# Narrowed last rounds of a triangular inverse, and earlier fetches for the output projection and the FFN, in a hybrid decoder layer on eight cores

## The diff under test

Three parts. (1) The matmuls of the inverse's rounds 5 and 6 run only on the blocks of the power that are not zero, and so do the operations that read their results; a new GpSimd step `tc` copies `R` after round 5 into `Tt`, and round 6 adds to one quarter of `Tt` only. The planner's durations are set anew. (2) `xr` has five buffers; blocks 0 to 2 and the norm weights `w2r` are asked for when the last attention head begins, block 3 after the last score, block 4 after the last mix. (3) The FFN's weight pairs 9 and 10 of pass 0 (`wup0b`) are asked for in the last head too, and no longer in the output projection. Buffers change places so that these tiles do not lie over the attention's.

```diff
+    NXR = 5
+    xr = bufs(ph, "xr", NXR - 1, [128, D], F32)
...
+    xr.append(sb(ph, "xr_last", [128, D], F32))
...
-        step(("q", c, 5), "pe", 1400, a, ready, banks=[("core", [("re", c, 5)]), ("core", [("le", c, 5)])])
-        step(("re", c, 5), "dve", 690, a, [("q", c, 5)])
-        step(("le", c, 5), "act", 600, a, [("q", c, 5)])
-        step(("q", c, 6), "pe", 800, a + 0.2, [("re", c, 5), ("le", c, 5), ("V", c - 3)], banks=[("core", [("re", c, 6)])])
-        step(("re", c, 6), "dve", 690, a + 0.2, [("q", c, 6), ("V", c - 3)])
+        step(("q", c, 5), "pe", 1100, a, ready, banks=[("core", [("re", c, 5)]), ("core", [("le", c, 5)])])
+        step(("re", c, 5), "dve", 550, a, [("q", c, 5)])
+        step(("le", c, 5), "act", 390, a, [("q", c, 5)])
+        step(("tc", c), "pool", 1200, a + 0.2, [("re", c, 5), ("V", c - 3)])
+        step(("q", c, 6), "pe", 450, a + 0.2, [("re", c, 5), ("le", c, 5)], banks=[("core", [("re", c, 6)])])
+        step(("re", c, 6), "dve", 420, a + 0.2, [("q", c, 6), ("tc", c)])
...
-        else:
+        elif r == 0:
             for h in range(4):
-                ins = P.matmul(core_bank("q", c, r)[:, hs(h)], lhsT=L[:, hs(h)], rhs=M4[:, h, 0 if r == 0 else 1, :], start=True, stop=True)
-        if r < 6:
+                P.matmul(core_bank("q", c, 0)[:, hs(h)], lhsT=L[:, hs(h)], rhs=M4[:, h, 0, :], start=True, stop=True)
+        elif r == 5:
             for h in range(4):
-                ins = P.matmul(core_bank("q", c, r, i=2 if 1 <= r <= 4 else 1)[:, hs(h)], lhsT=M4[:, h, 0, :], rhs=L[:, hs(h)], start=True, stop=True)
+                P.matmul(core_bank("q", c, 5)[0:96, h * 96:(h + 1) * 96], lhsT=L[:, h * 128:h * 128 + 96], rhs=M4[:, h, 1, 32:128], start=True, stop=True)
+            for h in range(4):
+                ins = P.matmul(core_bank("q", c, 5, i=1)[0:64, h * 64:(h + 1) * 64], lhsT=M4[:, h, 0, 64:128], rhs=L[:, h * 128:h * 128 + 64], start=True, stop=True)
+        else:
+            for h in range(4):
+                ins = P.matmul(core_bank("q", c, 6)[0:64, h * 64:(h + 1) * 64], lhsT=L[64:128, h * 128:h * 128 + 64], rhs=M4[64:128, h, 1, 64:128], start=True, stop=True)
...
+        if r == 5:
+            signal(A.activation(out=heads(Lt[c % 3][:])[64:128, :, 0:64], in_=core_bank("q", c, 5, i=1)[0:64, 0:256].rearrange("p (h t) -> p h t", h=4), func=AF.Copy), "le", c, 5)
...
-            signal(V.tensor_tensor(out=heads(Tt[c % 3][:]), in0=heads(core_bank("q", c, 6)[:, :]), in1=r_of(c), op=ALU.add), "re", c, 6)
+            R = r_of(c)[0:96, :, 32:128]
+            signal(V.tensor_tensor(out=R, in0=core_bank("q", c, 5)[0:96, 0:384].rearrange("p (h t) -> p h t", h=4), in1=R, op=ALU.add), "re", c, 5)
+        else:
+            V.wait_ge(*done("tc", c))
+            signal(V.tensor_tensor(out=heads(Tt[c % 3][:])[0:64, :, 64:128], in0=core_bank("q", c, 6)[0:64, 0:256].rearrange("p (h t) -> p h t", h=4), in1=r_of(c)[0:64, :, 64:128], op=ALU.add), "re", c, 6)
...
+    def pool_tc(c):
+        G.wait_ge(*done("re", c, 5))
+        if c >= 3:
+            G.wait_ge(*done("V", c - 3))
+        signal(G.tensor_copy(out=heads(Tt[c % 3][:]), in_=r_of(c)), "tc", c)
...
         for g in range(NG):
+            if g == NG - 4:
+                G.wait_ge(at_pe.sem, at_pe.at["S", last_of_head[2]])
+                pool_wup(wup0b, 9, 2, 0, wup0b_in)
             pool_sq(g)
-        G.wait_ge(o_dve.sem, o_dve.at["res", NOB - 8, 1])
-        pool_wup(wup0b, 9, 2, 0, wup0b_in)
...
+    def sp_xr(ob):
+        t0 = OB0 * 128 + 126 if ob == 0 else (OB0 + ob) * 128
+        SP.dma_start(out=xr[ob % NXR][rows(ob), :], in_=xl[t0:(OB0 + ob + 1) * 128, :]).then_inc(xr_in[ob % NXR], 16)
...
-        SP.wait_ge(at_pe.sem, at_pe.at[LAST_V])
-        for ob in OBS:
-            if ob == 2:
-                SP.dma_start(out=w2r[:], in_=nw_d[1:2, :].partition_broadcast(128)).then_inc(w2_in, 16)
-            if ob >= 3:
-                SP.wait_ge(o_dve.sem, o_dve.at["res", ob - 3, 1])
...
-            if ob >= 3:
-                sp_keep_h(ob - 2)
-                sp_hT(ob - 2)
+        SP.wait_ge(at_pe.sem, at_pe.at["S", last_of_head[2]])
+        for ob in range(3):
+            sp_xr(ob)
+        SP.dma_start(out=w2r[:], in_=nw_d[1:2, :].partition_broadcast(128)).then_inc(w2_in, 16)
+        SP.wait_ge(at_pe.sem, at_pe.at["S", NP - 1])
+        sp_xr(3)
+        SP.wait_ge(at_dve.sem, at_dve.at["mix", LAST_G])
+        sp_xr(4)
+        for ob in range(1, NOB - 2):
+            if ob + 2 >= NXR:
+                SP.wait_ge(o_dve.sem, o_dve.at["res", ob + 2 - NXR, 1])
+                sp_xr(ob + 2)
+            sp_keep_h(ob)
+            sp_hT(ob)
```

More of the change, by code:

```diff
@@ L314, in build_program @@
     HTW = HT0 + 2048
+    NXR = 5
+    ph = contextlib.ExitStack()
+    xr = bufs(ph, "xr", NXR - 1, [128, D], F32)
+    w2r = sb(ph, "w2r", [128, D], F32)
+    hsq = sb(ph, "hsq", [128, D], BF16)
+    ph.close()
+    Wd = sb(fh, "Wd", [128, 11 * 1024], BF16)
+    wup0b = sb(fh, "wup0b", [128, 2 * 2048], BF16)
     hnT = sb(fh, "hnT", [128, 8 * HTW], BF16)
@@ L317, in build_program @@
     hts = bufs(fh, "ht", 3, [128, D], F32)
-    wup0b = sb(fh, "wup0b", [128, 2 * 2048], BF16)
+    hr = hts
     hss = bufs(fh, "hss", 3, [128, 4], F32)
+    uacc = [bufs(fh, "uacc%d" % a, 2, [128, 384], F32) for a in range(3)]
+    sgt = bufs(fh, "sg", 2, [128, 384], F32)
+    actT = [bufs(fh, "act0", 11, [128, 384], BF16)]
     ph = contextlib.ExitStack()
[L322 to L325, removed]
+    xr.append(sb(ph, "xr_last", [128, D], F32))
     hn = bufs(ph, "hn", 2, [128, D], BF16)
@@ L329, in build_program @@
     ph.close()
[L330 to L333, removed]
+    actT.append(bufs(fh, "act1", 11, [128, 384], BF16))
     rs_.close()
@@ L631, in build_program @@
     g_last[0] = -1
+    last_of_head = {hp: max(p for p, (g, kb) in enumerate(pairs) if groups[g][0] == hp) for hp in range(4)}
     first_of_7 = min(p for p, (g, kb) in enumerate(pairs) if kb >= 28 or groups[g][1] >= 1536)
@@ L717, in build_program @@
     w2_in = sem("w2_in")
-    xr_in = [sem("xr_in%d" % i) for i in range(3)]
+    xr_in = [sem("xr_in%d" % i) for i in range(NXR)]
     hr_out = [sem("hr_out%d" % i) for i in range(3)]
@@ L947, in pe_q @@
                 P.matmul(core_bank("q", c, r, i=h // 2)[:, h % 2 * 256:(h % 2 + 1) * 256], lhsT=L[:, hs(h)], rhs=mr[:, h * 256:(h + 1) * 256], start=True, stop=True)
+        elif r == 0:
[4 more added lines that the diff above has]
+                P.matmul(core_bank("q", c, 5)[0:96, h * 96:(h + 1) * 96], lhsT=L[:, h * 128:h * 128 + 96], rhs=M4[:, h, 1, 32:128], start=True, stop=True)
+            for h in range(4):
+                ins = P.matmul(core_bank("q", c, 5, i=1)[0:64, h * 64:(h + 1) * 64], lhsT=M4[:, h, 0, 64:128], rhs=L[:, h * 128:h * 128 + 64], start=True, stop=True)
         else:
             for h in range(4):
-                ins = P.matmul(core_bank("q", c, r)[:, hs(h)], lhsT=L[:, hs(h)], rhs=M4[:, h, 0 if r == 0 else 1, :], start=True, stop=True)
-        if r < 6:
+                ins = P.matmul(core_bank("q", c, 6)[0:64, h * 64:(h + 1) * 64], lhsT=L[64:128, h * 128:h * 128 + 64], rhs=M4[64:128, h, 1, 64:128], start=True, stop=True)
+        if r < 5:
             for h in range(4):
-                ins = P.matmul(core_bank("q", c, r, i=2 if 1 <= r <= 4 else 1)[:, hs(h)], lhsT=M4[:, h, 0, :], rhs=L[:, hs(h)], start=True, stop=True)
+                ins = P.matmul(core_bank("q", c, r, i=2 if r >= 1 else 1)[:, hs(h)], lhsT=M4[:, h, 0, :], rhs=L[:, hs(h)], start=True, stop=True)
         signal(ins, "q", c, r)
@@ L1393, in act_le @@
         A.wait_ge(*done("q", c, r))
-        signal(A.activation(out=Lt[c % 3][:], in_=core_bank("q", c, r, i=2 if r < 5 else 1)[:, :], func=AF.Copy), "le", c, r)
+        if r == 5:
+            signal(A.activation(out=heads(Lt[c % 3][:])[64:128, :, 0:64], in_=core_bank("q", c, 5, i=1)[0:64, 0:256].rearrange("p (h t) -> p h t", h=4), func=AF.Copy), "le", c, 5)
+        else:
+            signal(A.activation(out=Lt[c % 3][:], in_=core_bank("q", c, r, i=2)[:, :], func=AF.Copy), "le", c, r)
     def act_E2(c):
@@ L1651, in dve_re @@
         if r == 5:
-            signal(V.tensor_tensor(out=r_of(c), in0=heads(core_bank("q", c, 5)[:, :]), in1=r_of(c), op=ALU.add), "re", c, 5)
-        else:
-            if c >= 3:
-                V.wait_ge(*done("V", c - 3))
-            signal(V.tensor_tensor(out=heads(Tt[c % 3][:]), in0=heads(core_bank("q", c, 6)[:, :]), in1=r_of(c), op=ALU.add), "re", c, 6)
+            R = r_of(c)[0:96, :, 32:128]
+            signal(V.tensor_tensor(out=R, in0=core_bank("q", c, 5)[0:96, 0:384].rearrange("p (h t) -> p h t", h=4), in1=R, op=ALU.add), "re", c, 5)
+        else:
+            V.wait_ge(*done("tc", c))
+            signal(V.tensor_tensor(out=heads(Tt[c % 3][:])[0:64, :, 64:128], in0=core_bank("q", c, 6)[0:64, 0:256].rearrange("p (h t) -> p h t", h=4), in1=r_of(c)[0:64, :, 64:128], op=ALU.add), "re", c, 6)
     def dve_in(c):
```

(21 more changed lines are left out.)

## The program it belongs to

```python
u   = RMSNorm(h) @ W_in
oA  = GatedDeltaNet(u[group A])        # 4 heads, dk = dv = 128, causal conv4, per-head decay
oB  = DiffAttention(u[group B])        # 4 heads, two 64-wide softmax maps each, 128-wide values
h   = h + concat(oA, oB) @ W_out
h   = h + W_down(silu(g) * v),  [g, v] = causal_dwconv3(RMSNorm(h) @ W_up)
```

```python
lower = where(strict, (k_beta @ k.T) * decay, 0.0)
sol   = triangular_solve(eye + lower, rhs, lower=True, unit_diagonal=True)
```

## Where the time went without the edit

| | before |
|---|---|
| median of 3 runs | 2047.6 us (2040.86 to 2048.05) |
| profiled execution: own time, span | 2054.95 us, 2053.4 us |
| spans of the 8 cores | 2036.1 to 2053.4 us |
| busy, share of the span | PE 86%, VectorE 71%, ScalarE 69%, GpSimd 17% |
| 80 to 450 us | PE busy 301.26 us, VectorE 300.96, ScalarE 286.96, GpSimd 98.94; granted TensorE clock 0.87; DMA share 0.12 |
| 450 to 740 us | PE busy 244.46 us, VectorE 229.05, ScalarE 225.93, GpSimd 92.98; granted clock 0.94; DMA share 0.08 |
| 960 to 1490 us | PE busy 468.31 us, ScalarE 470.08; DMA share 0.13 |
| 1515 to 1545 us | PE busy 26.49 us of 30; DMA share 1.12 |
| 1545 to 1560 us | PE busy 8.83 us of 15; DMA share 1.28 |

### Profiler output for the unedited kernel

One profiled execution on the slowest core, in us unless ns is written; L12 is line 12 of the kernel. 1 busy time (PEld: TensorE's weight loads), 2 busy tenths in 40 slices (PEclk: granted clock), 3 DMA queues, 4 the chain that ended last, 5 costly groups with the idle time before them and its releaser, 6 DMA issues.

```text
span 2053.4 us, 40984 instructions; the slowest of 8 cores (2036.1 to 2053.4 us)
## 1 busy us (share of the span) xinstructions
PE 1763.6 (86%) x10572; PEld 980.8 (48%) x10572; DVE 1464.8 (71%) x2650; ACT 1407.1 (69%) x2478; POOL 345.1 (17%) x501
## 2 busy tenths in 40 slices
PE   3787887788888888788888888888887999999998
PEld 2566666555656757533332222222233555565554
DVE  3788877878787785423458787878755888687676
ACT  4877769687878687445679999999933544364343
POOL 2431222323333143200020000000001200010000
PEclk9799878999999989799989999999998999999999
DMA  8321010101010003253262000000079941251221
GB/s 193 52 73 63 11 53 12 53 9 55 1 53 2 22 1 60 41 108 89 62 102 46 1 1 2 1 1 1 8 204 231 190 133 62 80 122 62 93 86 60
DMA packets 67486, 128.41 MB, mean 63 GB/s; under 512 B 26306, under 2 KB 38594, under 8 KB 65220
## 3 DMA queue, kind: packets, MB, share of 16 engines
q1 hardware_dynamic: 42324, 86.43, 14.2%
q0 software_dynamic: 24944, 39.37, 11.4%
HBM read 110.57 MB, written 34.60 MB: 71 GB/s over the span
## 4 chain that ended last, share of the span: by engine, by line
PE 51%; DVE 14%; ACT 14%; issue 12%; DMA 6%; POOL 1%; SPq 1%; DVEq 1%; ACTq 0%; POOLq 0%
PE upps L1207 11%; PE downps L1219 7%; PE pO L1137 6%; PE slot L1116 4%; ACT PT L1480 4%; DVE acc L1603 4%; PE projps L848 3%; PE dfps L1055 3%; PE coreps L947 3%; PE coreps L953 3%; DMA xr<-xl 2%; DVE PaP L1781 2%; DMA turn_in<-kTd 1%; PE dfv L1076 1%; PE coreps L950 1%
## 5 line engine op out<-in xcount | busy, mean ns | idle before, releaser
L1480 ACT ACTIVATE PT<-slot 128x1024 bf16<-128x1024 f32 x368 | 343.4, 1049 | 8.8 <-PE slot L1116 4.5
L1532 ACT ACTIVATE uacc<-upps,pp_s 128x384 f32<-128x384 f32 (+1 forms) x264 | 164.3, 634 | 235.7 <-PE upps L1207 225.8
L1841 DVE SCALAR_TENSOR_TENSOR uacc<-upps,pp_s,uacc 128x384 f32<-128x384 f32 (+1 forms) x528 | 270.5, 569 | 20.7 <-ACT uacc L1532 20.4
L1137 PE MATMUL pO<-PT,Vd 128*128 128x512 bf16 (+3 forms) x832 | 244.0, 375 | 21.1 <-DVE raw L1793 19.6
L1603 DVE SCALAR_TENSOR_TENSOR acc<-stg,pp_s,acc 128x512 f32<-128x512 f32 (+1 forms) x252 | 221.3, 886 | 8.3
L848 PE MATMUL projps<-xnT,wbuf 128*128 128x512 bf16 (+2 forms) x832 | 209.4, 401 | 7.8 <-ACT rsb L1321 3.2
L1781 DVE TENSOR_TENSOR PaP<-PaP,PT 128x1024 bf16<-128x1024 bf16 x240 | 175.5, 731 | 21.6 <-ACT PT L1480 2.4
L1116 PE MATMUL slot<-qTd,kTd 64*128 64x512 bf16 (+3 forms) x832 | 159.7, 376 | 25.6 <-ACT PT L1480 23.6
L1219 PE MATMUL downps<-Wd,act 128*128 128x512 bf16 x704 | 155.8, 382 | 3.7 <-DVE act L1851 3.4
L1207 PE MATMUL upps<-hnT,wup 128*128 128x386 bf16 (+1 forms) x1056 | 155.7, 309 | 2.1 <-DVE uacc L1841 2.1
L1116 PEld LDWEIGHTS slot<-qTd,kTd 64*128 64x128 bf16 x832 | 47.3, 93 | 198.7 <-issue 197.2
(11 more groups left out here) (235 smaller groups left out, 3317.9 us busy)
## 6 DMA issues: line engine op xcount, KB each, us to landing
out<-ht SPq DMA_DIRECT2D x48, 512.0 KB, 5.2
ht<-out SPq DMA_DIRECT2D x32, 512.0 KB, 4.1
xt<-xl SPq DMA_DIRECT2D x21, 512.0 KB, 4.2
xs<-xnT SPq DMA_DIRECT2D x8, 1024.0 KB, 4.8
xr<-xl SPq DMA_DIRECT2D x16, 512.0 KB, 5.8
wbuf<-w_in POOLq DMA_DIRECT2D x56, 128.0 KB, 4.1
Wd<-w_down POOLq DMA_DIRECT2D x22, 256.0 KB, 13.5
wup<-w_up POOLq DMA_DIRECT2D x16, 352.0 KB, 36.1
```

The lines of the kernel that those rows point to most:

```text
L1137: ins = P.matmul(pO[:, m * 512 + off:(m + 1) * 512], lhsT=Vd[:, kb * 512 + hp * 128:kb * 512 + (hp + 1) * 128], rhs=PT[p % NPT][:, m * 512 ...
L1480: A.activation(out=PT[p % NPT][:], in_=slot(("S", p))[:], func=AF.Exp, scale=0.125).then_inc(at_act.sem, 1)
L1532: A.activation(out=uacc[n % 3][w][:, 0:N], in_=up_ps[(2 * n + w) % 6][:, 2:N + 2], func=AF.Identity, scale=pp[:, wc + 2:wc + 3], bias=pp[: ...
L1841: V.scalar_tensor_tensor(out=uacc[n % 3][w][:, 0:N], in0=up_ps[(2 * n + w) % 6][:, j:j + N], scalar=pp[:, wc + j:wc + j + 1], in1=uacc[n % ...
```

## Forecast, written ahead of the run

It took waits with many short issue gaps to bound the delta-net stage, no engine being full, and a 9.9 us turn for two blocks the output projection; 2047.6 - 8 - 8 gave about 2031 us, range 2012 to 2047.

## On the chip

Change in run time: -0.87%.

| | before | after |
|---|---|---|
| median of 5 runs | 2047.6 us | 2031.94 us |
| ratio, 95% interval | | 0.9913, 0.9897 to 0.993 |
| spans of the 8 cores in the profiled execution | 2036.1 to 2053.4 us | 2012.2 to 2027.7 us |
| first matmul of the attention's projections, median of the cores | 861.0 us | 846.8 us |
| from there to the last such matmul | 172.5 us | 167.6 us |

The ratio stands for about 17.8 us of 2047.6 (14.3 to 21.1 by the interval). Comparisons leave out runs in which one die was disturbed. The five stretches are read from each core's first and last starts and are medians over the eight cores of one execution. Most of the gain lies in the delta-net stage and in the output projection; the attention and the FFN hardly moved.

A forecast was written before the change was run, and what follows sets the result against it.

The forecast's parts named there:

- its split: Whole kernel: 8 us net gained in the delta-net stage and 8 us in the output projection.
- the first stage: Delta-net stage: no engine full, PE's matmuls and VectorE's convolution share the chain of waits; net 8 us gained.
- up to 27 us of PE time freed: Delta-net rounds 5 and 6: matmuls scaled by columns fall from 2.05 to 1.20 us a chunk, over 32 chunks.
- those lines' share of the chain of waits: Delta-net stage: two thirds of 3.4% and a sixth of 6.7% of 660 us, 22 us, some 9 us going.
- a danger: Delta-net stage: the planner's new order loses more, within the 25 us over 32 chunks of the strongest opposite case.
- 1 us for all of them: Delta-net stage: GpSimd copies lie beside a shorter matmul, results wanted a chunk later, so only 1 us is charged.
- The other way that the forecast named: Delta-net copy and new order lose 25 us against the projection's 8, ending at 2065 us; slower by over 0.5%: 0.10.
- the two early x blocks: Output projection: two blocks of x fetched early save about half a block's wait, 2.5 us.
- the turn of 9.9 us for two blocks: Output projection: addition, norm, transpose, load of x, addition set the pace; five buffers do not shorten it.
- the first term: Output projection: moving the two weight pairs out gives back 5.5 us.
- the second: Output projection: the two blocks fetched early save 2.5 us.
- the long turn: Output projection: one turn took 15.4 us, with a 9.44 us load, while the weight pairs came in; 5.5 us recoverable.

## Review

### Why the prediction was right, and where its split was wrong

The kernel fell from 2047.6 to 2031.94 us, ratio 0.9913 (0.9897 to 0.993). The forecast was 2031 us, from 8 us in the delta-net stage and 8 us in the output projection. The total is right; the split and the reason in the first stage are not, so that the total came out this close is in part luck.

The main cause of the measured gain is the delta-net stage: with the narrowed rounds, the GpSimd copy and the planner's new durations alone, the kernel took 0.9962 of its time before (0.9942 to 0.9981), and the median of its eight cores' spans was 10.8 us less. With the fetches alone the ratio was 0.9969 (0.9954 to 0.9984), and the median core 6.2 us less. The sum, 17.0 us, or 14.1 us by the ratios, agrees with the whole change's 17.8 us (14.3 to 21.1). Within the delta-net stage the gain comes from the narrowed matmuls and from the new order of the engines' steps that the planner made of its new durations, in shares of the same size or with the order ahead.

*Narrowed matmuls.* The forecast counted up to 27 us of PE time freed, scaling by columns; the narrowed matmuls take 45.4 us instead of 65.6, so 20.2 us less. It then took 9 us off the end, by those lines' share of the chain of waits. This step failed. With the operations narrowed and the order of PE, ScalarE and VectorE left as it was, the kernel took 1.0002 of its time before (0.999 to 1.0015). Against the same order with the copy at full width that is 4.1 us on the median core, and 5.0 us in the new order; by the start of the attention's projections in single executions it is 6.6 and 6.1 us. A share of the chain told what these lines held, not what would end when they shrank. Up to the attention's projections, PE's busy time fell by only 8.0 us in the old order and 11.6 us in the new, and its idle time grew by 2.3 and 4.8 us (means of the eight cores).

*The planner's durations.* The forecast named the new order only as a danger. With the new durations the plan gave all engines another order, which was worth 8.5 us on the median core at full width and 9.4 us narrowed; by the start of the attention's projections, 6.0 and 5.5 us. So it is about half of the stage's gain or more, and no closer figure is settled. It acts on PE's waits: PE's idle time up to the attention's projections fell from 145.5 to 134.6 us at full width, and from 147.9 to 139.4 us narrowed. A part of that is PE's wait, in round 5, for ScalarE's copy of the power before: on core 1 it fell from 12.2 to 7.0 us and from 10.4 to 6.2 us. Which waits make up the rest was not followed, and the order includes the place of the copy among GpSimd's steps. Only the order and the narrowing together move the measured time beyond its interval; the new order at full width took 0.9994 (0.9978 to 1.001).

*The GpSimd copy.* The forecast put one copy at 1.37 us and charged 1 us for all of them. A copy ran in 0.73 us, about half, but in the old order at full width the copies cost the median core 2.7 us (ratio 1.0019, 0.9992 to 1.0046). The other way that the forecast named, 25 us lost to the copy and the new order, did not come.

*Clock.* Something the forecast left out took back part of the gain. In 80 to 840 us the granted clock was 0.91 in the mean of the cores before, 0.91 with the copy alone and 0.90 with the new order at full width; with narrowed operations it was 0.90 in the old order and 0.89 in the new. A level of 1.0 is 2.4 GHz and 0.5 is 1.2 GHz; the stage mixes both. One core's row of the kernel before, and then of the one with narrowed rounds and new order but the old fetches: us, busy time of PE, its weight loads, VectorE, ScalarE and GpSimd, then the granted clock, DMA share and GB/s.

```profile
core 1: us, PE busy (x) PEld busy (x) DVE busy (x) ACT busy (x) POOL busy (x), PEclk, DMA share, GB/s
80.00:840.00 760.00, 626.25 (x4552) 476.26 (x4549) 599.87 (x1146) 584.88 (x1236) 230.01 (x313) 0.91 0.12 34
```

```profile
core 1: us, PE busy (x) PEld busy (x) DVE busy (x) ACT busy (x) POOL busy (x), PEclk, DMA share, GB/s
80.00:840.00 760.00, 627.18 (x4574) 468.84 (x4572) 587.66 (x1153) 581.68 (x1239) 250.50 (x346) 0.88 0.12 34
```

On this core PE is busy as long as before though its matmuls have shrunk and few more fit in, while VectorE's 12 us stay saved. The stage's own projection matmuls of 512 columns, which nothing changed, took 412 ns in the mean of the cores before and 429 ns with narrowed rounds and new order; times 768 that is 13 us of PE time. Nearly all of them take either about 379 or about 627 ns, and the share above 500 ns grew from 13 to 20%. Narrowing by itself raised the mean from 414 to 421 ns in the old order and from 424 to 429 ns in the new, 4 to 6 us; the larger part, 6 to 8 us, came with the new order, which also cut PE's idle time. So the lower clock follows both, each seen in two pairs of kernels with one execution of each; what the clock alone costs was not tested.

*The output projection.* The forecast was 5.5 us for the weight pairs moved out, 2.5 us for the two early x blocks, and no change of the turn of 9.9 us for two blocks. With the weights alone moved the projection went from 86.1 to 80.7 us, 5.4 us, and with five x buffers and x asked for early as well it took 79.1. So the first term was right, the second 1.6 us, and turns of 10.1 and 10.2 us stay after. The load of x in the long turn took 9.44 us against 5.7, while the weights came from another engine's queue and landed in 11.0 us instead of 2.7. The Trainium skill, "DMA: Bandwidth & Descriptors", "Issuing engines are not separate DMA queues", says that transfers started by different engines run on the same 16 DMA engines and interleave; by that rule, the trace agrees: DMA share 1.28 in that stretch, and the turn back at about 10 us with the weights gone.

*The stretch.* The forecast took the delta-net stage to end at about 740 us, and the description of the kernel has the attention's projections up to about 960 us. In the trace of before they run from 861.0 to 1031.5 us on the median core, and the delta-net stage ends only shortly before. The chain's shares were read on 660 of some 780 us. Over 80 to 862 us the two lines of matmuls hold 3.6 and 6.9%, which by the same reasoning would have made 28 us held by the narrowed ones and 11 us gained: further from what narrowing measured, not nearer.

The numbers agreed because the errors went against each other: 9 us for the narrowing where it measured 4 to 7, 1 us for the copy where it cost 2.7, 8 us for the fetches where they brought 6.2 to 7.0, and nothing for the order, which brought 5 to 9.

### What to carry to other kernels

Where a planner lays out the work from estimated durations, a change of these estimates is a change by itself: time it with the operations as they were, and the operations with the order as it was, before the gain is put down to either. A line's share of the chain was no measure of what shortening it brings: here 9 us were read from it and 4 to 7 came, as idle time grew and the other matmuls ran slower. A bulk fetch in a stage whose DMA engines are full can be moved to one where they have room; its price was rightly read from the turn that it stretched, 5.5 us against 5.4 measured.

### What the runs showed of the hardware

- Narrow matmuls of this type did not shrink as their columns: 0.144 us busy each for 96 columns (18.4 us over 128) and 0.102 to 0.109 us for 64, against about 0.17 us for 128 (65.6 us over 384), so half the columns took some 60 to 64% of the time. The clock was slightly lower in the kernel after, and half of the matmuls of 64 columns also had 64 rows and 64 columns of weights, which was not separated.
- The GpSimd copy of 128x512 with a cast took 0.73 us in the mean, 0.61 us in the median and up to 1.47 us, against a mean of 1.28 us for a two-input operation of that size in the same profile. The Trainium skill, "GPSIMD Engine Reference", "3.1 Elementwise — side-by-side cycle accounting", gives 769 ns as measured for 512 elements at its best case; this trace's median is below that, and the measurement decides.
- An unchanged matmul of 512 columns took about 379 or about 627 ns. The share above 500 ns was 14% with the copy alone, 17% when other matmuls were narrowed, 18% when only the order changed and 20% with both, at a granted clock of the stage of 0.91, 0.90, 0.90 and 0.89.
- Sixteen weight loads of 64 KB each landed in a median of 11.0 us in a stretch with a DMA share above 1, and in 2.7 us in the attention, where the share was 0.47 around them; the load of x beside them took 9.44 us against 5.7.
